# Attention weights of every second head turned by a DMA transpose

**Profile.** How to read it: one execution, slowest core, us unless ns; L and a number is a source line. 1 busy time by engine, 2 the same in 40 slices (tenths; PEclk the granted TensorE clock), 3 DMA queues, 4 the chain that set the end, 5 groups by cost and what they waited for, 6 DMA issues and landing times.

```text
span 2292.1 us, 29988 instructions; the slowest of 8 cores (2276.9 to 2292.1 us)
## 1 busy us (share of the span) xinstructions
PE 2032.1 (89%) x11936; PEld 1007.0 (44%) x11936; DVE 972.1 (42%) x1884; ACT 842.8 (37%) x1611; POOL 175.6 (8%) x394
## 2 busy tenths in 40 slices
PE   3999999699999999999888799888998889998598
PEld 1444444244444444445444445444454444454243
DVE  0456555133323233332155426645176453765232
ACT  2445444122222222233344344543445444443311
POOL 2011111000101010000000000001000010000100
PEclk8899999799999999999955599988999899999799
DMA  9976769993938567423421053425534264334441
GB/s 194 176 163 152 175 160 190 160 140 101 136 94 131 108 122 131 141 94 140 159 72 54 24 221 115 135 69 215 193 134 140 93 225 160 123 105 144 153 159 71
DMA packets 65043, 313.52 MB, mean 137 GB/s; under 512 B 8228, under 2 KB 8230, under 8 KB 48168
## 3 DMA queue, kind: packets, MB, share of 16 engines
q1 hardware_dynamic: 54440, 235.05, 29.9%
q0 software_dynamic: 10464, 76.55, 23.0%
HBM read 350.37 MB, written 63.44 MB: 181 GB/s over the span
## 4 chain that ended last, share of the span: by engine, by line
PE 75%; DMA 11%; DVE 6%; ACT 4%; issue 2%; POOL 1%; SPq 0%; DVEq 0%; ACTq 0%; POOLq 0%
PE ps L677 38%; PE ps L711 20%; DMA x<-wunits 9%; PE ps L756 3%; PE ps L732 3%; PE ps L768 3%; ACT hT L873 2%; DVE z L1155 2%; PE ps L631 2%; DVE PT L1163 2%; DMA slot<-wunits 2%; PE ps L670 2%; PE ps L783 1%; PE ps L758 1%; ACT P L938 1%
## 5 line engine op out<-in xcount | busy, mean ns | idle before, releaser
L677 PE MATMUL ps<-hT,slot 128*128 128x512 bf16 x4704 | 1073.6, 386 | 7.0 <-ACT hT L873 7.0
L677 PEld LDWEIGHTS ps<-hT,slot 128*128 128x128 bf16 x4704 | 452.1, 99 | 556.8 <-issue 48.0
L711 PE MATMUL ps<-slot,act 128*128 128x512 bf16 x1904 | 432.1, 383 | 3.0 <-DVE act L1071 3.0
L938 ACT ACTIVATE P<-z,stats 128x640 bf16<-128x640 f32 x256 | 211.8, 827 | 358.5 <-DVE stats L1155 279.5
L711 PEld LDWEIGHTS ps<-slot,act 128*128 128x128 bf16 x1904 | 182.5, 99 | 216.8 <-issue 11.3
L1078 DVE SCALAR_TENSOR_TENSOR th<-th,ps 128x512 f32<-128x512 f32 x198 | 135.7, 685 | 332.2 <-ACT th L920 332.2
L1155 DVE CUSTOM_DVE_ANT_0 z<-ps,bias 128x640 f32<-128x640 f32 x256 | 209.0, 818 | 114.5 <-PE ps L756 80.1
L920 ACT ACTIVATE th<-ps 128x512 f32<-128x512 f32 x198 | 117.6, 594 | 344.5 <-PE ps L677 344.3
L1125 DVE TENSOR_TENSOR tres<-ps,G 128x512 f32<-128x512 f32 x144 | 99.5, 692 | 293.0 <-ACT junk L910 267.3
L768 PE MATMUL ps<-ident,P 128*128 128x128 bf16 x1280 | 135.4, 248 | 70.3 <-DVE PT L1163 37.7
L910 ACT ACTIVATE junk<-ps 128x512 bf16<-128x512 f32 x144 | 85.9, 597 | 264.5 <-PE ps L711 262.3
(11 more groups left out here) (79 smaller groups left out, 1237.3 us busy)
## 6 DMA issues: line engine op xcount, KB each, us to landing
slot<-wbf SPq DMA_DIRECT2D x96, 1024.0 KB, 5.5
x<-x SPq DMA_DIRECT2D x141, 512.0 KB, 4.6
slot<-wunits POOLq DMA_DIRECT2D x29, 1024.0 KB, 26.2
wbf<-wunits POOLq DMA_DIRECT2D x23, 1024.0 KB, 18.2
bias<-bias_t SPq DMA_DIRECT2D x64, 320.0 KB, 3.4
x<-xa SPq DMA_DIRECT2D x28, 512.0 KB, 9.6
x<-wunits POOLq DMA_DIRECT2D x24, 512.0 KB, 11.5
out<-x SPq DMA_DIRECT2D x16, 512.0 KB, 2.8
```

Of the source, the lines that this page charges most:

```text
L677: ins = e.matmul(ps[:, bank, :], lhsT=W[:, kc, c0:c0 + 128], rhs=self.hT[:, kc, :], start=(kc == 0), stop=(kc == KC - 1))
L711: ins = e.matmul(ps[:, bank, :], lhsT=lhsT, rhs=W[:, j - j0, :], start=(j == 0), stop=(j == last - 1))
L938: e.activation(out=self.P[:, i % 3, :], in_=self.z[:, i % 2, :], func=AF.Exp, bias=self.st(96 + i % 3), scale=-1.0, accum_out=self.st(104 ...
```

**Old kernel.**

| what | value |
|---|---|
| time, median of 3 runs | 2295.15 us (lowest 2293.95) |
| the profiled execution's own time | 2293.89 us |
| its span, slowest core | 2292.1 us |
| PE busy | 2032.1 us, 89% of the span |
| DVE busy | 972.1 us, 42% |
| ACT busy | 842.8 us, 37% |
| PE transposes of P, line 768 | 135.4 us in 1280 instructions |
| DVE copies to PT, line 1163 | 124.7 us in 256 instructions |
| granted TensorE clock, 1200 to 1260 us (in the heads stage of t = 1) | 0.50 of full speed, PE busy 49.63 of 60 us |
| granted TensorE clock, 1380 to 1440 us (in the heads stage of t = 2) | 1.00 of full speed, PE busy 56.16 of 60 us |

**Computes.**

```python
NH, HEAD_DIM, CHUNK, LEFT_CHUNKS = 16, 64, 64, 8
scores = jnp.einsum("bqhd,bkhd->bhqk", qc, kb) + bias     # own chunk and 8 before
scores = jnp.where(valid, scores, NEG_INF)
p = jax.nn.softmax(scores, axis=-1)
out = jnp.einsum("bhqk,bkhd->bqhd", p, vb)
...
x = x + g_m * rms_norm(out @ w_out)
x = x + g_f * rms_norm(swiglu(modulate(rms_norm(x)), w_gate_up, w_down))
```

**Modification.** Odd steps no longer have a turn on PE, and so no copy on DVE. SyncE issues a DMA transpose from P to the odd buffer of PT instead, once the exponential is done and the pv of two steps earlier has read that buffer. The pv of an odd step, and the exponential that reuses the P buffer, wait for that transfer. `copy_pT` on DVE follows the "T" items and is unchanged.

```diff
@@ heads_items
-        if 2 <= i < n + 2:
+        if 2 <= i < n + 2 and i % 2 == 0:
             o.append(("T", t, i - 2))
@@
+def two_before(t, i):
+    return (t, i - 2) if i >= 2 else (t - 1, 62 + i)
@@ signals
+        self.PT_in = c("PT_in", 16)
@@ values (PE)
-            w.wait_ge(self.PT_done, (t, i))
+            if i % 2:
+                w.wait_ge(self.PT_in, (t, i))
+            else:
+                w.wait_ge(self.PT_done, (t, i))
@@ exp (ACT)
-            if i >= 3:
-                w.wait_ge(mm, ("T", t, i - 3))
+            before = (t, i - 3) if i >= 3 else (t - 1, (63, 61, 62)[i])
+            if before[0] and before[1] % 2:
+                w.wait_ge(self.PT_in, before)
+            elif before[0]:
+                w.wait_ge(mm, ("T",) + before)
@@ sp_program
+        def turn_P(t, i):
+            before = two_before(t, i)
+            w.wait_ge(self.exp_done, (t, i))
+            if before[0]:
+                w.wait_ge(self.mm, ("pv",) + before)
+            e.dma_start_transpose(out=self.PT[:, 1, :].rearrange("p (a b) -> p a b", b=128), in_=self.P[:, i % 3, :]).then_inc(
+                self.PT_in.sem, self.PT_in.add((t, i)))
+
         work = []
+        for n, item in enumerate(ORDER):
+            if item[0] == "soft" and item[2] % 2:
+                before = two_before(item[1], item[2])
+                work.append((max(n, AT[("pv",) + before] if before[0] else 0), 0, n, turn_P, item[1:]))
```

**After the run.** The edit saved 0.66% of the run time.

The changed kernel is a little faster: 2280.04 us (fastest 2277.04) against 2295.15 us (fastest 2293.95). The ratio is 0.9934, with a 95% interval of 0.992 to 0.9948; over all nine runs of each kernel the medians are 2280.6 and 2297.31 us. Measured a second time the ratio was 0.9919 (0.9881 to 0.9957). Forecast was 2465 us, with 0.71 for slower. Times and ratios, where nothing else is said, are medians of runs in which neither half of the chip is slowed, and for the first four experiments, on a chip whose cores 0 to 3 ran at a lower granted clock with every kernel, those of the slowest of cores 4 to 7.

The account below looks back on a forecast made before the run. PE was taken to bound the heads stages, working its list in order and held by whatever delivers PT last. Losses of 77 us in t = 1 and 96 us in later pairs, together about 170, gave 2465 us, between 2270 and 2800.

Parts of the forecast that it names:

- the saving: Heads stages, 128 pairs of steps: five transposes, 0.69 us of PE, leave each pair; at most 88 us of PE.
- the landing: Transfer of P to the odd PT buffer in the heads stages: estimated to land after 6 us.
- the 173 us of the sum: Heads stages: 77 us lost in t = 1 and 96 us in the later pairs, given together as about 170 us.
- What bounds the stages: Heads stages: PE works its list in order, and a step's pv is held by whatever delivers PT last; no size.
- The stage t = 1 was to lose 77 us: Heads stage t = 1: each of 32 pairs grows from 4.2 to about 6.6 us, 2.4 more, 77 us.
- The loop: Odd steps share one PT buffer: transfer waits for the odd pv before, next odd pv for the landing; 3.7 us free in t = 1.
- The later 96 pairs: Pairs after t = 1: 6 us just fits, but transfers queued behind a load lose 2 to 4 us; 1 us average, 96 us.
- The strongest way to the other side: Heads stages: landing within 3.4 us, t = 1 unchanged, 96 later pairs each regain 0.5 us; about 2245 us; faster by over 2%: 0.14.

Follow-up runs that it names:

- the first four experiments: Changed kernel with second odd PT buffer, 2224.6 us; kernel before with weight loads cut to an eighth, 2288.8; changed kernel with these loads, 2225.8; changed kernel without transfers, 2191.6.

**Why the prediction was wrong.**

The main cause of what was measured: taking half of the turns off PE, and their copies off DVE, shortens the four heads stages by some 95 us, and the landings of the transfers give 77 of these back, so that the kernel gains 0.66% (2295.15 to 2280.04 us). Both numbers come from a kernel with its transfers left out: its stages take 671 us on one core, against 766 for the kernel before and 748 for the changed one, on the same core number but in other executions. The kernel before with shortened loads of weights, run beside the one of 671, had 764.

Two steps of the prediction failed, the saving and the landing, and neither alone turns the sign: landings at 77 us with no saving would have made the kernel slower, and so would a saving of 95 us with landings at the 173 us of the sum. The measured time lies within the stated range, 2270 to 2800 us, because the range was wide and not because its account held.

- *What bounds the stages: PE, with its list in order, held by whatever delivers PT last.* Right. With the turns put back on PE and only DVE's copy saved, the kernel took 2324.86 us against 2286.03 for the change as it is, on one chip; and of the 139 us that PE stands idle in the changed kernel's heads stages, 90.6 are waits for a landing.
- *The saving: "at most 88 us of PE", named and then left out of the sum.* The first step that failed. The change was charged for each late landing and credited with nothing. With landings free the stages were 95 us shorter, 26 in t = 1 (156 us became 129) and 69 in t = 2 to 4. The 88 was no bound either. It took the 0.69 us that five turns need in t = 1, where the granted clock was 0.51, for all pairs, while the turns took 135.4 us in all, so half of them 68. What it lacked is PE's waiting: of the 95 us some 60 are PE's busy time and some 35 its idle time, since its turns share one PSUM bank and wait there for DVE's copies, 76 us in the stages before.
- *The landing: an estimate of 6 us.* The second step that failed. With nothing ahead of it in the queue a transfer lands in 2.6 us (median of 43 of the 128 transfers on one core), less than the 320 KB of bias (3.4 us); over all 128 the median was 2.9 us on the slowest core. That P is turned in units of two bytes was no ground for doubling it. The stage t = 1 was to lose 77 us and gained 20.6; landings cost it about 6 (135 us, 129 with landings free). Its loop of pv, transfer and pv closes in about 3.3 us, and the 3.7 us that the trace of before showed free were enough. The Trainium skill, page "VectorE: DVE Perf Modes", section "The three transpose paths", gives 1309 ns for one 128x128 turned by DMA; five in a row by that figure would be 6.5 us, an estimate. The trace does not bear out such a sum: five blocks in one transfer took 2.6 us, issue included. No run here turns a single block.
- *The loop: one PT buffer for all odd steps, so a transfer starts only after the odd pv before it.* Right, but it weighs in the later stages and not in t = 1, where the sum put it. With a second odd buffer the wait for landings fell from 90.6 to 29.9 us and the stages by 48.5 us, 5.5 of them in t = 1, and the kernel took 0.972 of the time of the one before.
- *The later 96 pairs lose 1 us each behind loads of weights, 96 us.* The mechanism was right and the size near. In t = 2 to 4, landings cost about 71 us (612.6 us with them, 541.5 without transfers). But it is not 1 us on most pairs: 29 waits of up to 11 us do it, two thirds of their time behind loads of weights issued earlier. With these loads cut to an eighth, the change is worth 63 us instead of 15. The stages t = 2 to 4 together came out at +2 us, not +96, since the uncredited saving there is 69 (610.5 to 541.5). The Trainium skill, page "DMA: Bandwidth & Descriptors", section "Queues, rings and completion order", says that each DMA engine takes the descriptors of a ring in order. The trace agrees: the transfer that took 10.97 us landed 0.6 us after the last load issued ahead of it.
- *The strongest way to the other side: a landing within 3.4 us, t = 1 unchanged, the later pairs each 0.5 us better, 2245 us.* The landing was as said there when nothing stood ahead of it, and the two halves came out the other way round: t = 1 gained, the later stages did not.

What stays open: how the 30 us of waits that are left with two odd buffers would move if the transfers had a queue of their own; that was not tried. So the runs do not separate a transfer's place in its queue from the sharing of the DMA engines. That all 85 transfers with something still landing ahead of them, on one core, landed 0.5 to 3.3 us after the last of it speaks for the queue.

**What to carry to other kernels.**

When work moves from the bounding engine to a DMA, write down both sides: the time taken off the engine, stage by stage, and the landing with what will stand ahead of it in the queue. A transfer that a step waits for wants two things: a buffer that is free as early as its data is ready, and no bulk loads issued just before it. Here one more 1280-byte buffer per partition was worth over twice what the change itself gave (48.5 against 18.5 us of the heads stages).

**What the runs showed of the hardware.**

- A transposing transfer of 128x640 bf16 from SBUF to SBUF lands in a median of 2.6 us when nothing is ahead of it, and in up to 12.4 us behind 1 MB loads. Its issue takes SyncE 1.2 us in the median; that of a plain load takes 0.3 to 0.4 us.
- It is made of small packets: 86,016 more packets under 512 B for 128 transfers, 672 each (640 of 256 B, 32 of 4 B), 20.9 MB in all. They load the DMA engines out of proportion: in t = 2 the mean share rose from 0.36 to 0.62 while the rate rose from 127 to 159 GB/s. In that stage they moved 5.25 MB in 697 us of the engines' time, 7.5 GB/s for each engine, where the plain transfers beside them had 20 and before 22. The loads beside them landed only a little later (median 5.5 to 6.0 us).
- The granted clock was lower beside PE's stalls for landings: 0.88 in t = 2, against 0.91 before and 0.92 without the transfers. That the stalls lower it is not shown: with two odd buffers and a third of the stalls in that stage it was 0.89. It is a small part: over the four stages PE was busy 608.6 us for the work that took 594.5 without the waits, so at most 14 us.
